# Second attention: scores, maxima and exponentials one unit further ahead, probabilities scaled by GpSimd, two loads later

### What is the reference?

```python
def masked_softmax(s, mask):
    s = jnp.where(mask, s.astype(jnp.float32), -jnp.inf)
    m = jnp.max(s, axis=-1, keepdims=True)
    m = jnp.where(jnp.isfinite(m), m, 0.0)
    e = jnp.exp(s - m)
    return e / jnp.maximum(jnp.sum(e, axis=-1, keepdims=True), jnp.float32(1e-30))

# nsa_mixer, 8 heads: three branches, each gated
p_c = masked_softmax(sc, cmp_end[None, :] <= tq[:, None])   # 15 compressed keys
p_s = masked_softmax(ss, mask_s)                            # selected blocks
p_w = masked_softmax(sw, mask_w)                            # window
o = g[..., 0:1] * o_c + g[..., 1:2] * o_s + g[..., 2:3] * o_w

# moba_mixer, 8 heads, no past blocks at 256 tokens
p = masked_softmax(s_own, m_own).astype(v.dtype)
o = jnp.einsum('bhql,blhd->bqhd', p, vo)

# second block, first half
o = jnp.concatenate([o_n, o_m], axis=-1) @ w_o[l]
x = x + gate_m[:, None, :] * rms_norm_2(o, post_norm_mix[l])
```

### What was edited?

On all engines the work ahead of the transposes is issued one unit earlier: scores three units ahead, maxima and exponentials two. The small vectors (maximum, negative, sum, reciprocal) get three buffers in place of two. VectorE ends a unit with its reciprocals, and GpSimd multiplies the probabilities. The buffers of the probabilities and their wait (`t`, count i - 2) stay. Apart from that, the `cst` load waits for the tables and the rows of x, which share a semaphore now, and the memory's columns wait for three used units of mix_out.

```diff
-        mx = [sm(4), sm(4)]; nm = [sm(4), sm(4)]; sme = [sm(4), sm(4)]; rc = [sm(4), sm(4)]
+        mx, nm, sme, rc = ([sm(4) for _ in range(3)] for _ in range(4))
...
# attention_pe
-            scores(0)
-            scores(1)
+            for i in range(3):
+                scores(i)
             for i, u in enumerate(us):
-                if i + 2 < len(us):
-                    scores(i + 2)
+                if i + 3 < len(us):
+                    scores(i + 3)
                 pe.wait_ge(*N(nm_, "n", i + 1))
...
# attention_act
             exps(0)
+            exps(1)
             for i, u in enumerate(us):
-                if i + 1 < len(us):
-                    exps(i + 1)
+                if i + 2 < len(us):
+                    exps(i + 2)
                 act.wait_ge(*N(nm_, "t", i + 1))
...
# attention_dve, normalise(i)
-                nc.vector.tensor_tensor(u["pr"][:, :, 0:L], u["pr"][:, :, 0:L], cols(r, L), ALU.mult).then_inc(N(nm_, "n")[0], 1)
+                m.then_inc(S("att_rc"), 1)
...
             mask_max(0)
+            mask_max(1)
             for i, u in enumerate(us):
-                if i + 1 < len(us):
-                    mask_max(i + 1)
+                if i + 2 < len(us):
+                    mask_max(i + 2)
                 normalise(i)
                 if i >= 2:
                     lower(i - 2)
...
+        def attention_pool(g, nm_, us):
+            for i, u in enumerate(us):
+                g.wait_ge(S("att_rc"), i + 1)
+                a = u["pr"][:, :, 0:u["L"]]
+                g.tensor_tensor(a, a, cols(rc[i % 3], u["L"]), ALU.mult).then_inc(N(nm_, "n")[0], 1)
...
-            sp.dma_start(x[:, :, :], A["x"][0].rearrange("(h p) d -> p h d", p=P)).then_inc(S("rows_in"), 16)
+            sp.dma_start(x[:, :, :], A["x"][0].rearrange("(h p) d -> p h d", p=P)).then_inc(S("tab_in"), 16)
...
-            for k in range(4):
-                g.wait_ge(S(f"x_in{k}"), 16)
+            g.wait_ge(S("tab_in"), 32)
             g.dma_start(cst[:, :], A["const"]).then_inc(S("cst_in"), 16)
...
             g.dma_start(memt[:, :, :], A["mem"].rearrange("b (h p) d -> p (b h) d", p=P)).then_inc(S("mem_in"), 16)
+            g.wait_ge(S("unit_used"), 2 * (PH["mix_out"].unit0 + 3) + CREDIT)
             g.dma_start(columns_in[1][:, :, :], A["mem_columns"]).then_inc(S("mem_in"), 16)
...
+            attention_pool(g, "natt", nsa_units() + moba_units())
```

More of the change, by code:

```diff
@@ L658, in exps @@
                     a = u["pr"][:, h, 0:u["L"]]
-                    m = nc.scalar.activation(a, a, ACT.Exp, bias=nm[i % 2][:, h:h + 1], scale=u["scale"],
-                                             accum_out=sme[i % 2][:, h:h + 1])
+                    m = nc.scalar.activation(a, a, ACT.Exp, bias=nm[i % 3][:, h:h + 1], scale=u["scale"],
+                                             accum_out=sme[i % 3][:, h:h + 1])
                 m.then_inc(N(nm_, "e")[0], 1)
@@ L707, in mask_max @@
                     link(nc.vector.tensor_tensor(pr[:, :, L - P:L], ps[:, :, L - P:L], rows(C("causal"), 4), ALU.add))
-                link(nc.vector.tensor_reduce(mx[i % 2], pr[:, :, 0:L], AX.X, ALU.max))
-                nc.vector.tensor_scalar(nm[i % 2], mx[i % 2], -u["scale"], None, ALU.mult).then_inc(N(nm_, "m")[0], 1)
+                link(nc.vector.tensor_reduce(mx[i % 3], pr[:, :, 0:L], AX.X, ALU.max))
+                nc.vector.tensor_scalar(nm[i % 3], mx[i % 3], -u["scale"], None, ALU.mult).then_inc(N(nm_, "m")[0], 1)
             def normalise(i):
@@ L714, in normalise @@
                 dve.wait_ge(*N(nm_, "e", i + 1))
[L715 to L724, removed]
-                nc.vector.tensor_tensor(u["pr"][:, :, 0:L], u["pr"][:, :, 0:L], cols(r, L), ALU.mult).then_inc(N(nm_, "n")[0], 1)
+                if i >= 3:
+                    dve.wait_ge(*N(nm_, "n", i - 2))
+                r = rc[i % 3]
+                link(nc.vector.tensor_scalar(sme[i % 3], sme[i % 3], 1e-30, None, ALU.max))
+                if u["coef"] is None:
+                    nc.vector.reciprocal(r, sme[i % 3]).then_inc(S("att_rc"), 1)
+                    return
+                link(nc.vector.reciprocal(r, sme[i % 3]))
+                g, br = u["coef"]
+                gt = gates[:, u["hf"] * 24:u["hf"] * 24 + 24].rearrange("p (h b) -> p h b", b=3)[:, 4 * g:4 * g + 4, br]
+                m = nc.vector.tensor_tensor(r, r, gt, ALU.mult)
+                if br == 0:
+                    link(m)
+                    m = nc.vector.tensor_scalar(r, r, C("cmp_valid", u["hf"], 1), None, ALU.mult)
+                m.then_inc(S("att_rc"), 1)
             def lower(i):
@@ L1549, in raw_square @@
                 if s == 0:
-                    act.wait_ge(S("tab_in"), 16)
-                    act.wait_ge(S("rows_in"), 16)
+                    act.wait_ge(S("tab_in"), 32)
                 elif s == 1:
@@ L2150, in _ @@
                     todo[at + s - 1] = [lambda it, g=g, s=s: conv(g, s)]
-            phase(PH["wi0"], {}, head={3: [lambda it: (raw_lower(0, 6), raw_lower(0, 7))], 5: [lambda it: (dve.wait_ge(S("tab_in"), 16), raw_mean(0), raw_scale(0))]})
+            phase(PH["wi0"], {}, head={3: [lambda it: (raw_lower(0, 6), raw_lower(0, 7))], 5: [lambda it: (dve.wait_ge(S("tab_in"), 32), raw_mean(0), raw_scale(0))]})
             for k in range(1, 5):
```

### What does the profiler show before the change?

The page is one execution under the profiler, slowest core; times in us unless marked ns, Lnnn a source line. Parts: engine busy times, 40 slices in busy tenths (PEclk is TensorE's granted clock), DMA queues, the critical chain, the costliest instruction groups (busy, mean ns, idle before and its releaser), DMA issues.

```text
span 2755.4 us, 35837 instructions
## 1 busy us (share of the span) xinstructions
PE 2691.3 (98%) x13834; PEld 2293.0 (83%) x13834; DVE 1769.2 (64%) x2030; ACT 1319.1 (48%) x1683; POOL 166.7 (6%) x137
## 2 busy tenths in 40 slices
PE   8999999999999999999999999998989999999998
PEld 8999878888888888888888799887868888887887
DVE  4467588776577888665555564656775746645455
ACT  5455454544445444434544544455454344354443
POOL 0001700000000000000000002630000000000000
PEclk9999999999999999999999999998999999999999
DMA  8554088877487878775555466630756867755553
GB/s 314 166 166 138 17 307 312 283 274 263 151 282 252 303 247 301 248 256 184 185 189 204 156 213 201 207 129 27 269 166 198 291 196 248 256 183 183 187 187 130
DMA packets 293175, 583.57 MB, mean 212 GB/s; under 512 B 9328, under 2 KB 46224, under 8 KB 291760
## 3 DMA queue, kind: packets, MB, share of 16 engines
q1 hardware_dynamic: 291056, 568.05, 61.2%
q0 software_dynamic: 1264, 10.49, 0.9%
q10 hardware_dynamic: 720, 3.15, 0.3%
HBM read 579.55 MB, written 2.10 MB: 211 GB/s over the span
## 4 chain that ended last, share of the span: by engine, by line
PE 93%; DVE 3%; POOL 1%; ACT 1%; DMA 1%; issue 1%; SPq 0%; DVEq 0%; ACTq 0%
PE GP L1049 28%; PE GP L1051 28%; PE GP L1050 28%; PE TA L1002 2%; PE TB L1002 1%; PE TB L625 1%; DVE wlo L2007 1%; DMA raw<-in_w_mix_out 1%; PE TB L444 1%; PE GP L419 1%; PE GP L602 0%; DVE ada_acc L1995 0%; POOL flat L912 0%; DVE x L2458 0%; POOL t L912 0%
## 5 line engine op out<-in xcount | busy, mean ns | idle before, releaser
L2007 DVE TENSOR_TENSOR wlo<-raw,whi 128x1024 fp32r<-128x1024 f32 (+2 forms) x904 | 1093.0, 1222 | 808.8 <-ACT whi L1509 799.2
L1509 ACT CAST whi<-raw 128x1024 fp32r<-128x1024 f32 (+2 forms) x904 | 923.6, 1029 | 1169.5 <-PE GP L1051 1100.0
L1049 PE MATMUL GP<-whi,hhi 128*128 128x512 f32 (+2 forms) x1792 | 688.3, 384 | 16.4 <-DVE wlo L2007 15.0
L1051 PE MATMUL GP<-whi,hlo 128*128 128x512 f32 (+2 forms) x1792 | 680.8, 380 | 0.0
L1050 PE MATMUL GP<-wlo,hhi 128*128 128x512 f32 (+2 forms) x1792 | 680.5, 380 | 0.0
L1049 PEld LDWEIGHTS GP<-whi,hhi 128*128 128x128 f32 x1792 | 337.9, 189 | 68.9 <-issue 15.3
L1051 PEld LDWEIGHTS GP<-whi,hlo 128*128 128x128 f32 x1792 | 337.8, 189 | 52.1
L1050 PEld LDWEIGHTS GP<-wlo,hhi 128*128 128x128 f32 x1792 | 338.1, 189 | 50.7 <-issue 1.0
L1049 PE MATMUL GP<-whi,bhi 128*128 128x512 f32 x704 | 276.7, 393 | 0.2 <-DVE blo L2068 0.2
L1995 DVE SCALAR_TENSOR_TENSOR ada_acc<-raw,csig,ada_acc 128x512 f32<-128x512 f32 x360 | 270.1, 750 | 10.2
L1051 PE MATMUL GP<-whi,blo 128*128 128x512 f32 x704 | 274.3, 390 | 0.0
(11 more groups left out here) (450 smaller groups left out, 2484.4 us busy)
## 6 DMA issues: line engine op xcount, KB each, us to landing
raw<-in_w_up SPq DMA_DIRECT2D x108, 1024.0 KB, 5.3
raw<-in_w_down SPq DMA_DIRECT2D x108, 1024.0 KB, 5.2
raw<-in_w_ada SPq DMA_DIRECT2D x96, 1024.0 KB, 5.1
raw<-in_w_gate SPq DMA_DIRECT2D x44, 1024.0 KB, 5.3
raw<-in_w_in SPq DMA_DIRECT2D x48, 856.0 KB, 4.7
raw<-in_w_xkv SPq DMA_DIRECT2D x32, 1024.0 KB, 5.6
raw<-in_w_in SPq DMA_DIRECT2D x24, 1024.0 KB, 5.1
raw<-in_w_in SPq DMA_DIRECT2D x24, 864.0 KB, 4.7
```

Source lines behind the costliest of these rows:

```text
L1049: pe.matmul(o, ahi[:, kt, t], whi[r][:, k, 0:q.width], start=first, stop=False)
L1051: m = pe.matmul(o, alo[:, kt, t], whi[r][:, k, 0:q.width], start=False, stop=last)
L1509: nc.scalar.copy(whi[(2 * g + s) % NRING][:, :, 0:q.width], raw[j % NSLOT][:, 2 * s:2 * s + 2, 0:q.width])\
L2007: TTo(wlo[r][:, :, 0:q.width], raw[j % NSLOT][:, 2 * s:2 * s + 2, 0:q.width], whi[r][:, :, 0:q.width].bitcast(F32), ALU.subtract).then_inc ...
```

### How fast was the old version?

| what | us |
|---|---|
| profiled execution, its own time | 2757.16 |
| its span | 2755.4 |
| TensorE busy in the span | 2691.3 |
| VectorE, ScalarE, GpSimd busy in the span | 1769.2, 1319.1, 166.7 |
| 1842 to 1922 us (second attention): TensorE, VectorE, ScalarE busy | 66.06, 53.97, 47.42 |
| the same stretch: granted clock of TensorE, as a share of full speed | 0.85 |
| TensorE's one wait in the first 60 us, for the first split weights | 10.9 |
| `cst` load issued by GpSimd | at 18.09 |
| seventh unit of mix_out's first round issued (its condition is the new one of the memory columns) | at 352.28 |
| memory rows and memory columns issued by GpSimd | at 357.1 and 357.8 |

### Did it help?

Slower: a run takes 0.93% more time than it did.

The changed kernel takes 2776.95 us (median of 8 runs, 2774.04 to 2780.13) where the kernel before took 2749.29 us (8 runs beside it, 2748.83 to 2757.21): 1.0093 times, 95% interval 1.0082 to 1.0104. By the medians it is 27.7 us slower, by the means (2776.83 and 2751.12 us), from which the ratio comes, 25.7.

What follows compares the result with a forecast made beforehand. The prediction took TensorE as the limit, not full in the second attention, where its transposes wait for scaled probabilities. Waits near 22 us in place of 12.5 added about 9 us, giving 2758 us, range 2744 to 2768.

Steps and rivals of the forecast that it cites:

- The loop of about 5.5 us: Second attention: one transpose follows the other through mask, maximum, small operations, GpSimd's 1.90 us and hand-overs, 5.5 us by estimate.
- the sum: Second attention: some ten of sixteen turns wait 1.5 to 3 us, about 9 us more in all, giving 2758 us.
- the two moved loads carry nothing: At the start and at the memory columns: moved loads feed nothing TensorE waits for; the columns' condition was already met.
- The transposes' waits for scaled probabilities: Second attention: TensorE's transposes wait near 22 us for scaled probabilities in place of 12.5, about 9 us more.
- the scores that TensorE has beside the loop: Second attention: beside the 5.5 us loop TensorE has only one unit's scores, about 2.5 us.
- GpSimd as the slower engine: Second attention, 256-column unit: scaling takes 1.24 us off VectorE and gives GpSimd the same multiplication at 1.90 us.
- its 9 us: Second attention: the added waiting of TensorE's transposes, near 22 us in place of 12.5, about 9 us more.

### Why was the prediction wrong?

The forecast was slower, 2758 us, with a range up to 2768; the kernel took 2776.95. It moved the way that was forecast, and the loop behind it was there, but the sum missed.

**The main cause.** With the maxima two units ahead of the scaling and only three probability buffers, the maxima of unit i+2 wait until unit i-1 is transposed, and on VectorE they stand ahead of the reciprocals of unit i. So transpose, maxima, reciprocals, scaling and the next transpose follow one another. That costs TensorE about 12 us of added waiting, and about 16 us more because its instructions then run at a lower clock. With the old lead put back and GpSimd still scaling the kernel took 2751.99 us; with the reciprocals moved ahead of the maxima, and nothing else put back, 2754.86; with a fourth probability buffer 2758.76. Each opens the loop at another place, and each gives back 18 to 25 of the 27 us.

**That the two moved loads carry nothing** held: with the later loads alone the kernel before took 2750.35 us, 1.0001 times its time, and the memory columns were issued right behind the memory rows as before.

**The loop of about 5.5 us,** from the end of one transpose through maxima, reciprocals and scaling to the next, held: between two transposes of 256-column units the trace of the changed kernel has 5.4 us where it was read off.

**The transposes' waits for scaled probabilities, forecast near 22 us in place of 12.5,** were a little small. They are 24.7 us, 12.2 us more where the forecast had 9. In that pass the scores that TensorE has beside the loop took 1.9 us, where the forecast had about 2.5, and the wait was 3.6 us. TensorE's idle time in the attention went from 13.9 to 27.8 us by the two traces.

**The step that failed is the sum: waits were all that it added,** as if the products between them kept their durations. They did not. In the changed kernel TensorE's instructions in the attention took 74.5 us at a granted clock of 0.80, with stretches at 0.50. In the kernel before, in the profile that the forecast read, they took 66.9 us at 0.85; in the kernel before with only the two loads moved, the same attention took 58.1 us at 0.98. Against that last, which spans 2746.9 us and so lies where most runs of the kernel before lie, the attention is 28.4 us longer: 12.1 us of idle time and 16.3 us of slower instructions. So more than half of the loss is the clock, and of the 19 us between forecast and measurement about 16 are the clock and 3 the waits, by these two traces. With three extra products put ahead of eleven of the sixteen waits for scaled probabilities, so that TensorE worked in them, the granted clock was 1.00, the value products fell from 34.0 to 22.2 us, and the kernel took 2768.88 us, though 30.8 us of products had been added. The Trainium skill, "TensorE: Matmul & The Clock Gate", section "What's actually happening", says that the array runs at 1.2 GHz when it has been idle and at 2.4 GHz when it has been busy. The trace agrees: in half-microsecond windows from 1866 to 1901 us the granted clock is 0.50 or 1.00 except in the windows in which it changes, with 0.50 through one run of value products, so a mean such as 0.80 stands for a mixture of the two.

The profile read for the forecast was of an execution of 2757.16 us, with the attention at 0.85, while the forecast added its 9 us to the median of 2749. That clock of 0.85 stood among the numbers read beforehand and had no term in the sum.

**GpSimd as the slower engine** was counted at 1.90 us for 256 columns; it measured 1.89, against 1.22 to 1.24 on VectorE. With the scaling put back on VectorE and the lead kept the kernel took 2770.89 us, so the engine is about 6 us of the 27, and with the old lead put back it costs nothing that can be measured (2751.99 us, 1.0003 times the kernel before). The Trainium skill, "GPSIMD Engine Reference", section "3.1 Elementwise — side-by-side cycle accounting", has a two-input addition of 2048 float32 elements 1.96 times slower than on VectorE. Here, for a multiplication with one operand broadcast along the row, it is 1.89 over 1.22, 1.55 times, and the measurement decides.

What stays open is the clock's exact course. The fourth buffer left 16.9 us of TensorE's idle time at a clock of 0.88, the old lead 16.2 us at 0.95, and the attention of the kernel before 13.9 us at 0.85 in one execution and 15.7 us at 0.98 in another. The sum of idle time alone does not give the clock, and no run here varied the place of the pauses by itself.

### What carries over to other kernels?

When work is issued one unit earlier and the buffers stay as they are, ask which wait this brings, in each engine's order, ahead of the work that the next unit needs. Here one more buffer gave back 18 us, and exchanging two calls on VectorE, without a buffer, 22 us. The Trainium skill, "Perfetto Trace Analysis", section "Optimization Strategy", says that a gap that repeats on the engine that should be full can mean too little room for the next tile's buffer. The traces agree in part: of 24.7 us in 11 waits for scaled probabilities a fourth buffer left 13.8 us, and the exchange without a buffer 4.0 us. When a change makes TensorE wait, price its other instructions at both levels of the clock, not the wait alone, and look first at which clock the profile before was taken.

### What did the runs show of the hardware?

The attention of the kernel before, the same instructions in the same order, took 80.88 us in one execution and 73.85 in another, of a kernel that differs in two early loads, with about equal idle time, as the granted clock was 0.85 or 0.98; that is 7.0 of the 8.5 us between the two spans. And adding 30.8 us of products to an engine that waited made the changed kernel 8 us faster (2776.95 to 2768.88 us).
